# Hybrid encoder block: gated k and v weight loads, a 128-wide last v tile, and v's row scale in the probabilities

### What is the reference?

```python
h = rms_norm(x, attn_norm_w)                       # x: (2, 4096, 2048)
q, k, v, gate_b, gate_c, u = split(h @ w_in)       # 1024, 256, 256, 1024, 1024, 1024
# 8 query heads on 2 k/v heads, 128 queries against 3 blocks of 128 keys, ALiBi bias, a sink logit per head
probs = softmax(concat([q @ k.T * 128**-0.5 + bias, sink]))[..., :-1]
attn = probs @ v
conv = gate_b * dwconv3(gate_c * u)
x = x + concat([rms_norm(attn), rms_norm(conv)]) @ w_out
h = rms_norm(x)
x = x + (silu(dwconv3(h @ w_gate)) * (h @ w_up)) @ w_down    # d_ff = 5632
return rms_norm(x, final_norm_w)
```

### What was edited?

Six of the eight k and v weight loads wait until ScalarE has squared a piece of x, load q for piece 2q - 4. The first two `w_in` loads wait for the squares of pieces 29 and 31, the next two for the end of the k and v products. k's end is signalled ahead of v's. VectorE and ScalarE take piece 16 before they empty the first half's banks. v is written to bf16 unscaled; its last tile, two tokens, takes 128 columns of `h1T` as weights in all chunks but the last (the columns beyond the two are those of the next chunk and are never used). The key's row scale multiplies the probabilities instead of v, and the eleven column-shaped row sums, their logarithm, exponential and the eleven scalings of v are gone.

```diff
@@ pool_program, load_win
-        if i < 8:
-            e.wait_ge(s.xcd, min(4 + 2 * i, 16))
+        if i < 6:
+            e.wait_ge(s.sq1, 30 if i == 4 else 32)
         elif i < 12:
-            e.wait_ge(s.kv_mm, 2)
+            e.wait_ge(s.v_mm, 2)
...
     for q in range(8):
+        if q >= 2:
+            e.wait_ge(s.sq1, 2 * q - 3)
         e.dma_start(out=m.wkv[:, 2 * q:2 * q + 2, :].rearrange("p a b -> p (a b)"), in_=dt["w_kv"][q]).then_inc(s.d_wk[q], 16)
...
-        if i == 5:
+        if i == 6:
             e.dma_start(out=m.biasT.rearrange("p a b -> p (a b)"), in_=dt["biast"][:, :]).then_inc(s.d_bt, 16)
@@ pe_program, kv_chunk
+        if kc == 15:
+            ins.then_inc(s.k_mm, 1)
...
-            if sg == 1 and kc == 0 and jj == 0:
-                e.wait_ge(s.vraw, 2)
-            nk = 128 if j < 10 else 2
+            if sg == 1 and kc == 0 and jj in (0, 4):
+                e.wait_ge(s.vout, 1 if jj == 0 else 2)
+            nk = 2 if j == 10 and kc == 15 else 128
             c0 = 4 * 512 + 256 * jj
-            ins = e.matmul(ps[0:nk, c0:c0 + 256], lhsT=m.h1T[:, kc, 128 * j:128 * j + nk], rhs=m.wkv[:, kc, 256:512],
-                           start=(kc == 0 and jj % 2 == 0), stop=(kc == 15 and jj % 2 == 0))
+            ins = e.matmul(ps[0:nk, c0:c0 + 256], lhsT=m.h1flat[:, kc * EXT + 128 * j:kc * EXT + 128 * j + nk],
+                           rhs=m.wkv[:, kc, 256:512], start=(kc == 0 and jj % 2 == 0), stop=(kc == 15 and jj % 2 == 0))
@@ x_sums (now ahead of seg(1), before ahead of seg(2))
-        for j in range(11):
-            ins = e.matmul(ps[:, 7 * 512 + 400 + j:7 * 512 + 401 + j], lhsT=m.acc1[:, 128 * j:128 * j + 128], rhs=m.onesf[:, 0:1],
                            start=True, stop=True)
@@ act_program
-    def v_scaled():
-        e.wait_ge(s.r1, 4)
-        e.wait_ge(s.vraw, 4)
-        for j in range(11):
-            nk = 128 if j < 10 else 2
-            ins = e.activation(out=m.vtok[0:nk, j, :], in_=m.vraw[0:nk, j, :], func=AF.Copy, scale=st[0:nk, ST_R1 + j:ST_R1 + j + 1])
-        ins.then_inc(s.vn, 1)
...
-    for p in range(16):
+    for p in range(17):
         x_piece(p)
     k_out(0)
-    for p in range(16, 32):
+    for p in range(17, 32):
         x_piece(p)
@@ dve_program (v_out likewise stands behind piece 16)
-        e.tensor_copy(out=m.vraw[:, j0:j0 + 4, :].rearrange("p a b -> p (a b)"), in_=ps[:, 4 * 512:6 * 512]).then_inc(s.vraw, 1)
+        e.tensor_copy(out=m.vtok[:, j0:j0 + 4, :].rearrange("p a b -> p (a b)"), in_=ps[:, 4 * 512:6 * 512]).then_inc(s.vout, 1)
...
-        e.tensor_scalar_mul(out=m.pn[n % 3][0:nq, :], in0=m.pf[n % 2][0:nq, 0:384], scalar1=r).then_inc(s.pn, 1)
+        k0, nk = 128 * (i - 1), 384 if i < 9 else 258
+        e.scalar_tensor_tensor(out=m.pn[n % 3][0:nq, 0:nk], in0=m.pf[n % 2][0:nq, 0:nk], scalar=r, in1=m.r1bc[0:nq, k0:k0 + nk],
+                               op0=ALU.mult, op1=ALU.mult).then_inc(s.pn, 1)
```

More of the change, by code:

```diff
@@ L42 @@
 KRAW = SQ
-VRAW = KRAW + 10256
-assert VRAW + 11264 <= R1BC
+assert KRAW + 10256 <= R1BC
 NXB = 12
@@ L92 @@
 P_FW1, P_FW2, P_FB = P_FW0 + 44, P_FW0 + 88, P_FW0 + 132
-ST_MIN, ST_DEN, ST_RCP, ST_NSINK, ST_LN1, ST_R1 = 0, 3, 6, 9, 17, 32
+ST_MIN, ST_DEN, ST_RCP, ST_NSINK = 0, 3, 6, 9
 P_W2, P_WF, P_W1 = P_FB + 44, P_FB + 60, P_FB + 76
@@ L161, in __init__ @@
         self.h1T = cv(H1T, [16, EXT], BF16)
+        self.h1flat = cv(H1T, [16 * EXT], BF16)
         self.qT = cv(QT, [8, NQ], BF16)
@@ L168, in __init__ @@
         self.kraw = cv(KRAW, [2, EXT], F32)
-        self.vraw = cv(VRAW, [11, 256], F32)
         self.xb = [cv(MIXT + 2568 * i, [642], F32) for i in range(NXB)]
@@ L254, in __init__ @@
         self.acc1 = s("acc1")
-        self.kv_mm = s("kv_mm")
+        self.k_mm = s("k_mm")
+        self.v_mm = s("v_mm")
         self.kraw = s("kraw")
-        self.vraw = s("vraw")
+        self.vout = s("vout")
         self.st1_mm = s("st1_mm")
@@ L260, in __init__ @@
         self.kn = s("kn")
-        self.vn = s("vn")
         self.nsink = s("nsink")
@@ L453, in kv_chunk @@
                 bk = 2 * g + h
-                e.matmul(ps[:, bk * 512:bk * 512 + n], lhsT=m.wkv[:, kc, 128 * g:128 * g + 128], rhs=m.h1T[:, kc, c0:c0 + n],
-                         start=(kc == 0), stop=(kc == 15))
+                ins = e.matmul(ps[:, bk * 512:bk * 512 + n], lhsT=m.wkv[:, kc, 128 * g:128 * g + 128], rhs=m.h1T[:, kc, c0:c0 + n],
+                               start=(kc == 0), stop=(kc == 15))
+        if kc == 15:
+            ins.then_inc(s.k_mm, 1)
         order = (0, 1, 2, 3, 4, 5) if kc < 15 else (1, 0, 3, 2, 5, 4)
@@ L458, in kv_chunk @@
             j = VT[sg][jj]
-            if sg == 1 and kc == 0 and jj == 0:
-                e.wait_ge(s.vraw, 2)
-            nk = 128 if j < 10 else 2
+            if sg == 1 and kc == 0 and jj in (0, 4):
+                e.wait_ge(s.vout, 1 if jj == 0 else 2)
+            nk = 2 if j == 10 and kc == 15 else 128
             c0 = 4 * 512 + 256 * jj
-            ins = e.matmul(ps[0:nk, c0:c0 + 256], lhsT=m.h1T[:, kc, 128 * j:128 * j + nk], rhs=m.wkv[:, kc, 256:512],
-                           start=(kc == 0 and jj % 2 == 0), stop=(kc == 15 and jj % 2 == 0))
+            ins = e.matmul(ps[0:nk, c0:c0 + 256], lhsT=m.h1flat[:, kc * EXT + 128 * j:kc * EXT + 128 * j + nk],
+                           rhs=m.wkv[:, kc, 256:512], start=(kc == 0 and jj % 2 == 0), stop=(kc == 15 and jj % 2 == 0))
         if kc == 15:
-            ins.then_inc(s.kv_mm, 1)
+            ins.then_inc(s.v_mm, 1)
     def x_sums():
         e.wait_ge(s.acc1, 30)
-        e.wait_ge(s.vraw, 4)
+        e.wait_ge(s.vout, 4)
         for k in range(4):
-            e.matmul(ps[:, (4 + k) * 512:(4 + k) * 512 + 321], lhsT=m.onesf, rhs=m.acc1[:, 321 * k:321 * (k + 1)],
-                     start=True, stop=True)
-        for j in range(11):
-            ins = e.matmul(ps[:, 7 * 512 + 400 + j:7 * 512 + 401 + j], lhsT=m.acc1[:, 128 * j:128 * j + 128], rhs=m.onesf[:, 0:1],
+            ins = e.matmul(ps[:, (4 + k) * 512:(4 + k) * 512 + 321], lhsT=m.onesf, rhs=m.acc1[:, 321 * k:321 * (k + 1)],
                            start=True, stop=True)
@@ L531, in mix_values @@
         g = hq // 4
-        if n == 0:
-            e.wait_ge(s.vn, 1)
         e.wait_ge(s.ptc, n + 1)
@@ L570, in pe_program @@
                 column_sums(0, k, 4 + k)
-        if x == 2:
+        if x == 1:
             x_sums()
@@ L729, in k_out @@
     def k_out(sg):
-        e.wait_ge(s.kv_mm, sg + 1)
+        e.wait_ge(s.k_mm, sg + 1)
         n = KN[2 * sg]
@@ L740, in x_scales @@
         e.activation(out=m.ln1.rearrange("p (a b) -> p a b", a=4, b=321), in_=src, func=AF.Ln, scale=1.0 / D, bias=m.epsT).then_inc(s.r1, 1)
-        e.activation(out=st[:, ST_LN1:ST_LN1 + 11], in_=ps[:, 7 * 512 + 400:7 * 512 + 411], func=AF.Ln, scale=1.0 / D,
-                     bias=m.epsT).then_inc(s.r1, 1)
-        e.wait_ge(s.r1, 2)
+        e.wait_ge(s.r1, 1)
         e.activation(out=m.r1bc, in_=m.ln1, func=AF.Exp, scale=-0.5).then_inc(s.r1, 1)
-        e.activation(out=st[:, ST_R1:ST_R1 + 11], in_=st[:, ST_LN1:ST_LN1 + 11], func=AF.Exp, scale=-0.5).then_inc(s.r1, 1)
         e.activation(out=m.r1sq, in_=m.ln1[:, 127:1156], func=AF.Exp, scale=-1.0).then_inc(s.r1, 1)
-    def v_scaled():
-        e.wait_ge(s.r1, 4)
-        e.wait_ge(s.vraw, 4)
-        for j in range(11):
-            nk = 128 if j < 10 else 2
-            ins = e.activation(out=m.vtok[0:nk, j, :], in_=m.vraw[0:nk, j, :], func=AF.Copy, scale=st[0:nk, ST_R1 + j:ST_R1 + j + 1])
-        ins.then_inc(s.vn, 1)
     def exp_scores(n):
@@ L796, in act_program @@
     x_scales()
-    v_scaled()
     for x in range(NSEG + 1):
@@ L895, in v_out @@
     def v_out(sg):
-        e.wait_ge(s.kv_mm, sg + 1)
-        j0 = VT[sg][0]
-        e.tensor_copy(out=m.vraw[:, j0:j0 + 4, :].rearrange("p a b -> p (a b)"), in_=ps[:, 4 * 512:6 * 512]).then_inc(s.vraw, 1)
[L899 to L902, removed]
+        e.wait_ge(s.v_mm, sg + 1)
+        j0, nj = VT[sg][0], len(VT[sg])
+        e.tensor_copy(out=m.vtok[:, j0:j0 + 4, :].rearrange("p a b -> p (a b)"), in_=ps[:, 4 * 512:6 * 512]).then_inc(s.vout, 1)
+        e.tensor_copy(out=m.vtok[:, j0 + 4:j0 + nj, :].rearrange("p a b -> p (a b)"),
+                      in_=ps[:, 6 * 512:6 * 512 + 256 * (nj - 4)]).then_inc(s.vout, 1)
     def seg_out(x):
@@ L910, in seg_out @@
             if x == 0:
-                e.wait_ge(s.r1, 3)
+                e.wait_ge(s.r1, 2)
             e.scalar_tensor_tensor(out=m.qT[:, b, SEG * k:SEG * (k + 1)], in0=src, scalar=-float(128 ** -0.5),
@@ L918, in seg_out @@
             if b == 8:
-                e.wait_ge(s.r1, 5)
+                e.wait_ge(s.r1, 3)
             e.tensor_tensor(out=m.u_sb[:, o:o + n], in0=src, in1=m.r1sq[:, o:o + n], op=ALU.mult).then_inc(s.seg_ev, 1)
```

### What did one profiled run look like?

How to read it: one execution, slowest core, us unless ns; L and a number is a source line. 1 busy time by engine, 2 the same in 40 slices (tenths; PEclk the granted TensorE clock), 3 DMA queues, 4 the chain that set the end, 5 groups by cost and what they waited for, 6 DMA issues and landing times.

```text
span 1430.9 us, 22012 instructions; the slowest of 8 cores (1427.5 to 1430.9 us)
## 1 busy us (share of the span) xinstructions
PE 1384.1 (97%) x8533; PEld 806.6 (56%) x8602; DVE 658.9 (46%) x1015; ACT 319.6 (22%) x586; POOL 121.5 (8%) x195
## 2 busy tenths in 40 slices
PE   4999999999999999999999999999999999999995
PEld 3566666666566655554455555445555445555475
DVE  3645666764633344443234444224443323444366
ACT  4533444452322311110001111001111001111221
POOL 1100000000010000000000000000000000100342
PEclk9999999999999999999999999999999999999997
DMA  9963333333766454443336443426444343940023
GB/s 227 219 104 55 59 60 53 52 60 61 220 153 99 76 105 78 75 74 60 70 66 103 78 78 64 75 47 115 74 75 76 68 80 61 172 82 16 0 89 148
DMA packets 34502, 126.16 MB, mean 88 GB/s; under 512 B 3936, under 2 KB 4064, under 8 KB 32352
## 3 DMA queue, kind: packets, MB, share of 16 engines
q0 software_dynamic: 23360, 97.30, 40.5%
q1 hardware_dynamic: 11040, 27.44, 5.6%
HBM read 213.63 MB, written 8.39 MB: 155 GB/s over the span
## 4 chain that ended last, share of the span: by engine, by line
PE 90%; DVE 3%; issue 2%; ACT 2%; DMA 2%; POOL 0%; SPq 0%; DVEq 0%; ACTq 0%; POOLq 0%
PE ps L616 22%; PE ps L636 21%; PE ps L656 16%; PE ps L490 14%; PE ps L552 8%; PE ps L691 3%; DMA arena<-xA 2%; DVE arena L1076 1%; PE ps L463 1%; PE ps L454 1%; PE ps L525 1%; PE ps L540 1%; PE ps L509 1%; PE ps L511 1%; PE ps L546 0%
## 5 line engine op out<-in xcount | busy, mean ns | idle before, releaser
L616 PE MATMUL ps<-arena 128*128 128x342 bf16 x2112 | 317.4, 308 | 0.0
L636 PE MATMUL ps<-arena 128*128 128x512 bf16 x1364 | 306.0, 381 | 2.4
L616 PEld LDWEIGHTS ps<-arena 128*128 128x128 bf16 x2112 | 206.0, 98 | 110.3
L490 PE MATMUL ps<-arena 128*128 128x342 bf16 (+1 forms) x1536 | 238.6, 310 | 0.9 <-ACT arena L735 0.9
L636 PEld LDWEIGHTS ps<-arena 128*128 128x128 bf16 x1408 | 138.0, 98 | 164.4 <-issue 0.2
L656 PE MATMUL ps<-arena 128*128 128x512 bf16 x1035 | 227.3, 379 | 1.1
L846 ACT ACTIVATE arena<-arena 128x1024 f32<-128x1024 f32 x44 | 54.6, 1241 | 606.7 <-DVE arena L1048 606.7
L490 PEld LDWEIGHTS ps<-arena 128*128 128x128 bf16 x1536 | 146.4, 98 | 69.6 <-issue 1.1
L656 PEld LDWEIGHTS ps<-arena 128*128 128x128 bf16 x1056 | 103.3, 98 | 124.7
L1048 DVE TENSOR_TENSOR arena<-ps,arena 128x1026 f32<-128x1026 f32 x44 | 54.0, 1227 | 207.7 <-PE ps L616 207.5
L1071 DVE TENSOR_TENSOR arena<-ps,arena 128x512 f32<-128x512 f32 x96 | 66.4, 692 | 156.5 <-PE ps L656 151.3
(11 more groups left out here) (98 smaller groups left out, 915.9 us busy)
## 6 DMA issues: line engine op xcount, KB each, us to landing
arena<-w_gate POOLq DMA_DIRECT2D x44, 512.0 KB, 5.1
arena<-w_up POOLq DMA_DIRECT2D x44, 512.0 KB, 5.1
arena<-w_down POOLq DMA_DIRECT2D x16, 1408.0 KB, 11.6
arena<-w_in POOLq DMA_DIRECT2D x32, 512.0 KB, 5.2
arena<-xT SPq DMA_DIRECT2D x16, 513.0 KB, 17.4
arena<-w_out POOLq DMA_DIRECT2D x16, 512.0 KB, 6.1
arena<-xB SPq DMA_DIRECT2D x16, 321.0 KB, 10.7
arena<-xA SPq DMA_DIRECT2D x16, 320.0 KB, 19.2
```

The costliest lines, as they stand in the source:

```text
L490: ins = e.matmul(ps[:, bk * 512:bk * 512 + n], lhsT=m.wob[:, (b + 4) % 8, kc, :], rhs=m.h1T[:, kc, c0:c0 + n], start=(kc == 0), stop=(kc = ...
L616: ins = e.matmul(ps[:, (GATE_BANK + k) * 512:(GATE_BANK + k) * 512 + SEG], lhsT=m.gub[:, sl, kc, :], rhs=m.h2T[:, kc, SEG * k:SEG * (k + 1 ...
L636: ins = e.matmul(ps[:, off:off + w], lhsT=m.gub[:, sl, kc, :], rhs=m.h2T[:, kc, cc:cc + w], start=(kc == 0), stop=(kc == 15))
```

### How fast was the old version?

| what | before |
|---|---|
| time, median of 3 runs | 1430.47 us (1430.3 to 1431.02) |
| profiled execution | 1431.9 us, span 1430.9 us |
| cores of the profiled execution | 1427.5 to 1430.9 us, granted clock 0.990 to 0.994 |
| TensorE busy | 1384.1 us (97%) |
| VectorE, ScalarE, GpSimd busy | 658.9, 319.6, 121.5 us |
| TensorE busy, 0 to 20, 20 to 30, 30 to 40, 40 to 50 us | 7.10, 5.60, 8.88, 7.62 us |
| granted clock in the same stretches | 1.00, 0.83, 1.00, 0.83 |
| transfers in them | 187, 255, 313, 314 GB/s, at a DMA share of 0.91 to 1.05 |

### Faster or slower?

Run time went down by 0.55%.

The changed kernel takes 1423.13 us (median of 4, 1422.2 to 1424.06) against 1430.51 us for the kernel before: a ratio of 0.9945 with a 95% interval of 0.9933 to 0.9958, or 7.4 us. 1419.5 us was forecast, with a range of 1415 to 1425. In some executions of several of these kernels the cores of one die or of both run at a lower clock and take 3 to 17% longer; these are left out of all times here.

The account below looks back on a forecast made before the run. Transfers, then ScalarE and TensorE working off arrived pieces, were taken to bound the first half of x, and TensorE all that follows; gains summed to 11 to 12 us, against possible small losses, giving 1419.5 us, range 1415 to 1425.

Parts of the forecast that it names:

- the largest term: First half of the x pieces: it ends near 36 instead of 40.2 us, a gain of 4 us.
- The first half of x: First x pieces, until 40.2 us: spread weight loads and no engine backlog end it near 36 us, gaining 4 us.
- arrive together: x pieces after 29.5 us: they land together, and ScalarE and TensorE work them off at about 1.1 us each until 40.2 us.
- The 33 us: First half's transfers: from the transfer rates, xA and the k and v weights (7.3 MB) are in at about 33 us.
- The stop between the halves: TensorE stands from 40.2 to 42.5 us; scaling piece 16 first and emptying k earlier saves about 1.2 us.
- The 128-wide tile: Second half's chunks: six full tiles make a chunk 1.2 us instead of 1.41 us, 15 x 0.2 = 3 us gained.
- k's output signalled earlier: Before the first projection: the earlier k output saves 0.7 us.
- The one-column products: The 22 one-column products on TensorE go, saving 2.35 us.
- The later first projection weight: First projection: its weight is asked for later, takes some 5 to 7 us to land, and may cost 1 us.
- The probabilities: Attention: their multiply on VectorE grows from 421 ns to about 0.5 us, 72 times, costing under 1 us given slack.

### Why was the prediction right in direction and range, and 3.6 us too low?

The kernel became faster by 7.4 us (1430.5 to 1423.1 us, ratio 0.9945) because TensorE, the bound from 40 us on, has less to do, fewer stops and a higher clock there. When attention starts it is 10.4 us ahead, and the parts are these (medians of the cores):

- 2.8 us: the last v tile, two columns wide, is loaded 128 wide. With the narrow tile put back alone, the stretch from the second half's start to the first projection grew from 20.5 to 23.3 us, and the kernel's ratio from 0.9945 to 0.9974 (1427.6 us).
- 2.4 us, and 1.4 us of lower clock behind them (1.7 us on the cores that had it): the one-column row sums are gone. With them put back alone, the stretch from the first projection to the first scores grew from 20.75 us to 23.1 or 24.8 us, and the ratio to 0.9963 (1427.6 us).
- 1.4 us: the new order where the banks are emptied, and 1.5 us of lower clock behind the old stop; 0.9 us: k's end is signalled ahead of v's. These are read from the traces, and no run shows them alone.
- 2.2 us are given back under attention, and the gates on the k and v weight loads are worth nothing that shows.

The reading on which the largest term rested is answered by the timeline of ScalarE in the kernel before (core 1, squares of pieces 8, 9, 11 and 13):

```profile
29.55 0.74 ACT L725 ACTIVATE arena<-arena 128x640 f32<-128x640 f32 x1 [1.59 <-DMA arena<-xA]
30.55 0.74 ACT L725 ACTIVATE arena<-arena 128x640 f32<-128x640 f32 x1 [0.26 <-DMA arena<-xA]
...
32.85 0.74 ACT L725 ACTIVATE arena<-arena 128x640 f32<-128x640 f32 x1 [0.22 <-DMA arena<-xA]
...
35.29 0.74 ACT L725 ACTIVATE arena<-arena 128x640 f32<-128x640 f32 x1 [0.35 <-DMA arena<-xA]
```

- **The first half of x, forecast 4 us shorter: wrong.** It ended at 40.2 us, as before. The step that failed is that the pieces of x after 29.5 us "arrive together" and are a backlog of ScalarE and TensorE, so that the half would end near 36 once the backlog was gone, with xA and the weights (7.3 MB) in at 33 us. They did not arrive together. In the kernel before, the pieces landed one every 0.9 to 1.3 us from 28.8 us on, the last one at 36.6 us, and ScalarE still waited for some of them, as the rows above show; its 1.1 us per piece only happened to be about the pace of the transfers. In the changed kernel the last piece lands at 36.8 us. Its square starts 0.45 us after the landing in both (37.1 and 37.2 us). From the landing to the end of the half it is 3.6 us before and 3.4 us after: the backlog was worth 0.2 us and not 4 us, and the same limit, the transfers, stood there all along. The 33 us were also too early, since they counted only the bytes that are needed: 8.5 MB had moved before the last square in the kernel before and 8.3 MB in the changed one (slowest cores; in the latter 144, 267, 262, 218, 249 and 284 GB/s over 10, 10, 5, 5, 5 and 1.8 us), about 1 MB of it pieces of the second half, which queue behind. The order of the loads made no difference beyond chance: with the weights issued at once the second half starts at 40.36 us, with gates four pieces earlier at 41.33 us, as changed at 40.60 us, and between 40.6 and 41.9 us in three more kernels with the changed kernel's own loads. Only fewer bytes moved it: with half of the weights left out the last square starts at 31.4 us and the second half at 37.25 us. The Trainium skill, DMA: Bandwidth & Descriptors, section Queues, rings and completion order, says that a DMA engine takes turns between the queues that have work. The trace agrees: in the kernel before, a piece of x was squared about every 2.8 us while weights were queued beside it, and one about every 1.1 us after that. Holding the weights back turned the order around and left the sum of the bytes as it was.
- **The stop between the halves, forecast 1.2 us: about right, but the clock was left out.** Taking piece 16 before the banks are emptied, and signalling k ahead of v, cut TensorE's stop from 2.38 us to 0.40 us on five of the eight cores, and the second half starts 2.0 us earlier at an unchanged end of the first. Some of that stop has only moved: the first chunk of the second half now waits inside for the banks and takes 1.94 us, where it took 1.40 us, so 1.4 us are won. Behind the 2.38 us stop, seven of the eight cores of the kernel before ran at a lower clock and took 1.5 us longer over the second half than the eighth, which did not. That 1.5 us is gone too.
- **The 128-wide tile, forecast 3 us: right.** 2.8 us, measured alone: 0.2 us in each of 14 chunks. The Trainium skill, TensorE: Matmul & The Clock Gate, section Weight-path perf modes, says that the fast weight load is on when the number of weights is 128 and the type isn't FP32. This case shows the stop of 0.21 us ahead of the two-column load and not which part of the load path makes it.
- **k's output signalled earlier, forecast 0.7 us: right.** The wait before the first projection fell from 0.95 us to 0.10 us. The 4.6 us won in the second half are thus 2.8 us of the tile, 0.9 us of this wait and 1.5 us of clock, less the 0.5 us that the stop's rest now costs inside it.
- **The one-column products, forecast 2.35 us: right, but the clock was left out.** 2.37 us on every core, and 1.67 us more on five of the eight cores of the kernel before, whose granted clock was 0.83 to 0.92 between 70 and 80 us, part of that time at 1.2 instead of 2.4 GHz. The engine never stood still there; it ran 22 short products of 0.1 us each ahead of the fall.
- **The later first projection weight, forecast up to 1 us of loss: none.** It was asked for at 54.6 us and TensorE didn't wait for it at 61.7 us, nor on any other core. The margin is thin: in the six experiments, four cores of 48 waited 0.3 to 2.0 us for it.
- **The probabilities, forecast under 1 us: too small.** The term was mis-sized twice. The two-tensor multiply takes 618 ns and not 0.5 us, against 421 ns before; and the slack of VectorE is an average, which is gone where the wide conv steps stand between two attention blocks. Attention takes 272.5 us instead of 270.3 us, and 270.2 us with the plain multiply put back alone. The Trainium skill, VectorE: DVE Perf Modes, section Mode 2×_2P, says that an operation with one tensor operand in SBUF can use both read ports, and one with two tensors cannot. An estimate from that page's clock of 0.96 GHz and 384 columns, 200 ns at two results per cycle and 400 ns at one, gives a difference of 200 ns; the trace agrees with 197 ns (618 less 421).

Summed, gains of 11 to 12 us were forecast and 10.4 us are there when attention starts. The first half and the stop together gave 1.4 us where 5.2 us were forecast, 3.8 us too little. That was almost made up by luck: 1.4 us of clock at the row sums and 1.5 us of clock in the second half, which the sum lacked. Without these 2.9 us the time, by an estimate from these numbers, would have come out near 1426 us, outside the range. Against the gains stood losses of up to 2 us, of which the forecast of 1419.5 us took off almost nothing; 2.2 us came. The rest, 8.1 us on the median core against 7.4 us of the whole time, lies in the slowest core of eight.

### What carries over to other kernels?

This stage, fed by a saturated set of transfers, wasn't shortened by changing their order: count the bytes up to the last one that is needed, with those of later stages that are queued beside them, and take the landing of the last one from the trace and not from the mean rate. Work that follows its input at the input's pace looks like a backlog; look at whether the engine still waits between the pieces. Very narrow matmul operands cost more than their columns here: a stop ahead of a two-column load in each chunk, and a lower clock behind a run of one-column products. A scale moved to another operand is paid on the engine that applies it: price the new form by a row of the same form, and ask what that engine holds up at its busiest place and not on average.

### What did the runs show of the hardware?

The two-column weight load was busy for 0.08 us but had 0.21 us of idle load path ahead of it, each time; 128-column loads beside it had none. Loading 128 columns, most of them unused, was faster by 0.2 us per chunk.

TensorE's granted clock fell to the lower level while the engine was never idle: 22 one-column products over 2.35 us were followed by 1.67 us of lost time on three of eight cores in one kernel and five of eight in another, and by none in the six kernels without them.

Behind a stop of 2.38 us, TensorE's granted clock was 0.73 to 0.93 in the 5 us windows from 40 to 50 us on seven of eight cores, which cost them 1.5 us; one core kept 1.00. Behind stops of 0.40 us it stayed at 1.00.

A 256 KB converting load took 9.3 us (median) to land under the stream of x when gated, against 15.9 us when all eight were queued at once, and that difference was worth nothing that shows.
